# The first feed-forward block with seven half-size products in its up product, and its down product in two passes

**Profile.** How to read it: one execution, slowest core, us unless ns; L and a number is a source line. 1 busy time by engine, 2 the same in 40 slices (tenths; PEclk the granted TensorE clock), 3 DMA queues, 4 the chain that set the end, 5 groups by cost and what they waited for, 6 DMA issues and landing times. The chain is left out here.

```text
span 3216.6 us, 40246 instructions
## 1 busy us (share of the span) xinstructions
PE 2870.1 (89%) x15609; PEld 2465.3 (77%) x15609; DVE 2113.7 (66%) x3148; ACT 1178.8 (37%) x1678; POOL 830.0 (26%) x328
## 2 busy tenths in 40 slices
PE   4989999799999999998669667879998999999996
PEld 3879997697888888877547665779877878877885
DVE  7626774655455454655379886974534677779999
ACT  5424444222222222223256544651422344443331
POOL 1213331213233323342121531212113133322221
PEclk9989998799999999999879778999999999999998
DMA  6733333402111111111222432122111144456442
GB/s 231 262 115 73 73 77 128 159 26 73 40 53 39 53 51 41 51 53 50 63 72 88 134 78 57 45 72 103 40 40 60 55 161 151 159 195 226 150 148 79
DMA packets 133358, 307.53 MB, mean 96 GB/s; under 512 B 55060, under 2 KB 74007, under 8 KB 116935
## 3 DMA queue, kind: packets, MB, share of 16 engines
q1 hardware_dynamic: 128167, 287.82, 26.9%
q10 hardware_dynamic: 4320, 14.29, 1.3%
q0 software_dynamic: 704, 3.15, 0.3%
HBM read 236.14 MB, written 72.23 MB: 96 GB/s over the span
## 5 line engine op out<-in xcount | busy, mean ns | idle before, releaser
L1083 PE MATMUL psum<-h_hi,w_hl 128*128 128x512 f32 x1600 | 495.1, 391 | 8.6 <-POOL w_hl L1072 5.2
L453 PE MATMUL psum<-w_hl,h_hi 128*128 128x256 f32 (+1 forms) x1920 | 357.1, 289 | 28.7 <-POOL w_hl L416 14.5
L1083 PEld LDWEIGHTS psum<-h_hi,w_hl 128*128 128x128 f32 x1600 | 300.5, 188 | 73.2 <-POOL w_hl L1072 6.0
L453 PEld LDWEIGHTS psum<-w_hl,h_hi 128*128 128x128 f32 x1920 | 308.2, 198 | 30.5 <-issue 15.4
L416 POOL TENSOR_TENSOR w_hl<-w_raw,w_hl 128x2048 fp32r<-128x2048 f32 (+2 forms) x40 | 185.2, 4631 | 563.9 <-ACT w_hl L408 563.9
L1083 PE MATMUL psum<-h_lo,w_hl 128*128 128x512 f32 x800 | 312.0, 390 | 0.0
L1423 DVE TENSOR_TENSOR residual<-residual,psum 128x512 f32<-128x512 f32 x176 | 120.2, 687 | 275.1 <-PE psum L1100 275.0
L1072 POOL TENSOR_TENSOR w_hl<-w_raw,w_hl 128x2048 fp32r<-128x2048 f32 x36 | 181.0, 5028 | 441.6 <-ACT w_hl L1066 441.6
L453 PE MATMUL psum<-h_hi,w_hl 128*128 128x512 f32 (+1 forms) x864 | 256.3, 381 | 38.1 <-POOL h_lo L3357 18.7
L453 PE MATMUL psum<-w_hl,h_lo 128*128 128x256 f32 (+1 forms) x960 | 275.9, 287 | 0.0
L453 PEld LDWEIGHTS psum<-h_hi,w_hl 128*128 128x128 f32 x864 | 161.8, 194 | 69.1 <-POOL h_lo L3357 19.1
(11 more groups left out here) (447 smaller groups left out, 6603.6 us busy)
## 6 DMA issues: line engine op xcount, KB each, us to landing
w_raw<-in_w_up SPq DMA_DIRECT2D x38, 1024.0 KB, 5.0
ffn_a_raw<-ffn_operands SPq DMA_DIRECT2D x56, 512.0 KB, 3.8
ffn_operands<-ffn_ro SPq DMA_DIRECT2D x16, 1024.0 KB, 4.7
ffn_w_down<-in_w_down SPq DMA_DIRECT2D x16, 1024.0 KB, 5.9
ada_w<-in_w_ada ACTq DMA_DIRECT2D x26, 512.0 KB, 4.7
w_raw<-in_w_in_T SPq DMA_DIRECT2D x12, 1024.0 KB, 6.6
ffn_operands<-ffn_ro SPq DMA_DIRECT2D x16, 768.0 KB, 3.2
ada_w<-in_w_ada SPq DMA_DIRECT2D x22, 512.0 KB, 5.2
```

The costliest lines, as they stand in the source:

```text
L453: mm = pe.matmul(out, lhs, rhs, start=t == 0 and p == 0, stop=t == KT - 1 and p == 2)
L1083: m = pe.matmul(k.bank[first_bank + b][:, :], w[:, t * CW + f * P:t * CW + (f + 1) * P], h[:, t, half * 512:half * 512 + 512], start=t == ...
```

**Timings so far.**

| | before |
|---|---|
| time, median of 3 runs | 3214.78 us (3214.15 to 3217.57) |
| time of the profiled execution | 3218.41 us |
| its span | 3216.6 us |
| TensorE matmul, busy | 2870.1 us, 89% of the span |
| VectorE, busy | 2113.7 us, 66% |
| ScalarE, busy | 1178.8 us, 37% |
| GpSimd, busy | 830.0 us, 26% |
| granted TensorE clock, mean | 0.942 |

**Reference program.**

```python
D_MODEL, SEQ, D_FF, CONV_WIDTH = 1024, 1024, 2816, 3
h2 = modulate(rms_norm(x, g_norm2[l]), shift2, scale2)
u = causal_depthwise_conv(h2 @ w_up[l], w_conv[l], b_conv[l])     # 1024 x 5632
val, gte = jnp.split(u, 2, axis=-1)
x = x + (1 + gate2[:, None, :]) * ((val * jax.nn.silu(gte)) @ w_down[l])
return rms_norm(x, g_final)
```

**Modification.** Of the 22 up chunks the first three stay as they are. In the other 19 each chunk is cut into halves over the width, over the tokens and over the two channel groups, and made of seven products of 12 matmuls (Strassen's scheme in Winograd's form) in place of eight. The sums of h that it needs are made once, the sums of the weights for each chunk on GpSimd, the sums of the products by VectorE out of PSUM. VectorE also takes the lower halves of the weights, and ScalarE the convolution's third tap. The result of a chunk is stored to HBM. The down product follows after all up chunks, in two passes over 512 tokens each: 11 pairs of chunks are summed in PSUM, weights and stored activations are loaded and split for each pass, and the residual, which is stored to HBM meanwhile and brought back, is added once. The norm of the first 512 tokens is issued during the second pass. Scratch for the residual is shared with the second block. The diff, cut to its core (added lines):

```diff
+    G, PLAIN, H, PAD = NF1, 3, 512, 2
...
+        def weight(s, i, j):
+            return k.w_raw[s][:, :].rearrange("p (t n) -> p t n", t=KT)[:, 4 * i:4 * i + 4, P * j:P * j + P]
+        def up_operand(g, p):
+            s = g % 2
+            return {1: weight(s, 0, 0), 2: weight(s, 1, 0), 3: weight(s, 1, 1), 7: weight(s, 0, 1),
+                    5: blocks(t1[:, :]), 6: blocks(t2[:, :]), 4: blocks(t4[:, :])}[p]
+        nth = lambda g, p: 7 * (g - PLAIN) + UP_ORDER.index(p)
+        slot = lambda n: ring[(n + 6) % 8]
...
+                def up(g, p):
+                    n, at = nth(g, p), 4 * (g % 2)
+                    pe.wait_ge(low_done, n + 1)
+                    if g == PLAIN and p in (5, 6, 3, 7):
+                        pe.wait_ge(s_lo, {5: 1, 6: 2, 3: 3, 7: 4}[p])
+                    bank = at + {1: 0, 6: 1, 5: 2, 7: 3, 2: 0, 3: 1, 4: 2}[p]
+                    old, here = 7 * (g - 2 - PLAIN), 7 * (g - PLAIN)
+                    if p == 2:
+                        pe.wait_ge(act_out, g - PLAIN + 1)
+                    elif p in (3, 4):
+                        pe.wait_ge(dve_out, here + {3: U2, 4: V5}[p])
+                    elif p == 1 and g < PLAIN + 2:
+                        pe.wait_ge(up_out, 4 * (g - 1))
+                    else:
+                        reached(pe, dve_out, old + {1: C11, 6: C12, 5: C21, 7: C22}[p])
+                    o_hi, o_lo = (blocks(slot(n)[:, i, :]) for i in range(2))
+                    h_hi, h_lo = A[p]
+                    for t in range(4):
+                        for m, (w, h) in enumerate(((o_hi, h_hi), (o_lo, h_hi), (o_hi, h_lo))):
+                            mm = pe.matmul(k.bank[bank][:, :], w[:, t, :], h[:, t, :],
+                                           start=t == 0 and m == 0, stop=t == 3 and m == 2)
+                    mm.then_inc(prod, 1)
...
+                def down(n, tile):
+                    pair = n % J
+                    for half in range(2):
+                        for f in range(2):
+                            for m, (i, j) in enumerate(((0, 0), (1, 0), (0, 1))):
+                                mm = pe.matmul(k.bank[2 * tile + half][:, :], a_set[n % 3][:, j, f, tile * P:(tile + 1) * P],
+                                               w_set[n % 3][:, i, f, half * H:half * H + H],
+                                               start=pair == 0 and f == 0 and m == 0, stop=pair == J - 1 and f == 1 and m == 2)
+                        if pair == J - 1:
+                            mm.then_inc(bank_mm, 1)
+                    if tile == 3 and pair < J - 1:
+                        mm.then_inc(pair_mm, 1)
...
+                for half in range(2):
+                    for pair in range(J - 2):
+                        n = half * J + pair
...
+                def taps(g):
+                    if g < PLAIN:
+                        act.wait_ge(up_out, 4 * g + 4)
+                    else:
+                        act.wait_ge(dve_out, 7 * (g - PLAIN) + C21)
+                    reached(act, mult, g)
+                    for i in range(2):
+                        act.activation(u[:, i, :], raw[:, i, PAD:PAD + S], ACT.Identity, scale=cw[:, g, i, 2:3],
+                                       bias=cw[:, g, i, 3:4]).then_inc(tapped, 1)
...
+                def h_upper(p, m):
+                    act.wait_ge(s_sum, m)
+                    if p == 7:
+                        act.wait_ge(up_mm, 4 * PLAIN)
+                    act.activation(A[p][0], full[p], ACT.Copy).then_inc(s_hi, 1)
...
+                for g in range(PLAIN, G):
+                    upper(g + 1, 1)
+                    taps(g - 1)
+                    first_sum(g)
+                    upper(g + 1, 6)
+                    upper(g + 1, 5)
+                    silu(g - 1)
+                    upper(g + 1, 7)
+                    upper(g + 1, 2)
+                    upper(g + 1, 3)
+                    upper(g + 1, 4)
...
+                def w_sums(g):
+                    s, at = g % 2, 4 * (g - PLAIN)
+                    pool.wait_ge(raw_in[s], 16 * ((g - PLAIN) // 2 + 1))
+                    reached(pool, low_done, 7 * (g - PLAIN))
+                    pool.tensor_tensor(blocks(t1[:, :]), weight(s, 0, 1), weight(s, 0, 0), ALU.subtract).then_inc(t_done, 1)
+                    pool.wait_ge(t_done, at + 1)
+                    pool.tensor_tensor(weight(s, 0, 1), weight(s, 1, 1), weight(s, 0, 1), ALU.subtract)\
+                        .then_inc(t_done, 1)
+                    pool.tensor_tensor(blocks(t2[:, :]), weight(s, 1, 1), blocks(t1[:, :]), ALU.subtract)\
+                        .then_inc(t_done, 1)
+                    pool.wait_ge(t_done, at + 3)
+                    pool.tensor_tensor(blocks(t4[:, :]), weight(s, 1, 0), blocks(t2[:, :]), ALU.subtract)\
+                        .then_inc(t_done, 1)
...
+                def lower(g, p):
+                    if g < G:
+                        n = nth(g, p)
+                        dve.wait_ge(op_hi, n + 1)
+                        dve.tensor_tensor(blocks(slot(n)[:, 1, :]), up_operand(g, p),
+                                          blocks(slot(n)[:, 0, :]).bitcast(F), ALU.subtract).then_inc(low_done, 1)
+                def corner(g, what):
+                    bank, base = 4 * (g % 2), 7 * (g - PLAIN)
+                    at = lambda i, j: raw[:, i, PAD + H * j:PAD + H * j + H]
+                    p, b, to, add = {U2: (6, 1, u2[:, :], u1), V5: (5, 2, v[:, :], u2), W: (7, 3, u2[:, :], u2),
+                                     C22: (7, 3, at(1, 1), v), C11: (2, 0, at(0, 0), u1), C12: (3, 1, at(1, 0), v),
+                                     C21: (4, 2, at(0, 1), u2)}[what]
+                    dve.wait_ge(prod, nth(g, p) + 1)
+                    if what == U2:
+                        dve.wait_ge(act_out, g - PLAIN + 1)
+                        reached(dve, dve_out, base)
+                    elif what in (V5, W):
+                        dve.wait_ge(dve_out, base + what - 1)
+                    else:
+                        dve.wait_ge(dve_out, base + W)
+                        dve.wait_ge(conved, 2 * g)
+                    dve.tensor_tensor(to, k.bank[bank + b][:, :], add[:, :], ALU.add).then_inc(dve_out, 1)
+                def conv_steps(g):
                     for j in (1, 0):
+                        for i in range(2):
+                            if j:
+                                dve.wait_ge(tapped, 2 * g + i + 1)
+                            else:
+                                dve.wait_ge(partly, 2 * g + i + 1)
+                            dve.scalar_tensor_tensor(out=u[:, i, :], in0=raw[:, i, j:j + S], scalar=cw[:, g, i, j:j + 1],
+                                                     in1=u[:, i, :], op0=ALU.mult, op1=ALU.add)\
+                               .then_inc(partly if j else conved, 1)
+                def times_silu(g):
+                    dve.wait_ge(silued, g + 1)
+                    reached(dve, stored[g % 2], 16 * (g // 2))
+                    dve.tensor_tensor(a[g % 2][:, :], u[:, 0, :], u[:, 1, :], ALU.mult).then_inc(mult, 1)
...
+                def w_lower(n):
+                    dve.wait_ge(w_hi, n + 1)
+                    dve.tensor_tensor(w_set[n % 3][:, 1, :, :], w_raw[n % 3][:, :, :],
+                                      w_set[n % 3][:, 0, :, :].bitcast(F), ALU.subtract).then_inc(w_lo, 1)
+                def a_lower(n):
+                    dve.wait_ge(a_hi, n + 1)
+                    dve.tensor_tensor(a_set[n % 3][:, 1, :, :], a_raw[n % 3][:, :, :],
+                                      a_set[n % 3][:, 0, :, :].bitcast(F), ALU.subtract).then_inc(a_lo, 1)
...
+                stepped(dve.tensor_tensor(full[5], q4(hh, 1, 0), q4(hh, 1, 1), ALU.add))
+                stepped(dve.tensor_tensor(full[5], full[5], q4(hl, 1, 0), ALU.add))
+                dve.tensor_tensor(full[5], full[5], q4(hl, 1, 1), ALU.add).then_inc(s_sum, 1)
+                stepped(dve.tensor_tensor(full[7], q4(hh, 0, 0), q4(hh, 1, 0), ALU.subtract))
+                stepped(dve.tensor_tensor(full[7], full[7], q4(hl, 0, 0), ALU.add))
+                dve.tensor_tensor(full[7], full[7], q4(hl, 1, 0), ALU.subtract).then_inc(s_sum, 1)
+                h_lower(5, 1)
+                dve.wait_ge(s_sum, 2)
+                dve.wait_ge(x_saved, 64)
+                stepped(dve.tensor_tensor(full[6], q4(hh, 1, 1), full[7], ALU.subtract))
+                dve.tensor_tensor(full[6], full[6], q4(hl, 1, 1), ALU.add).then_inc(s_sum, 1)
+                dve.wait_ge(s_sum, 3)
+                stepped(dve.tensor_tensor(full[3], q4(hh, 0, 1), full[6], ALU.subtract))
+                dve.tensor_tensor(full[3], full[3], q4(hl, 0, 1), ALU.add).then_inc(s_sum, 1)
+                h_lower(6, 2)
+                dve.wait_ge(padded, 1)
+                dve.wait_ge(conv_in, 16)
+                conv_steps(0)
+                dve.wait_ge(s_sum, 4)
+                h_lower(3, 3)
+                times_silu(0)
```

(251 more changed lines are left out.)

325 lines of the change are left out of this document (142 added, 183 removed).

**Outcome.** Run time went down by 1.5%.

The changed kernel takes 3167.26 us (median of 4 runs, 3163.54 to 3170.96), beside 3216.18 us for the kernel before in the same set: 49 us less, a ratio of 0.9847 with a 95% interval of 0.983 to 0.9864. The forecast was 3197 us.

The account below looks back on a forecast made before the run. The prediction took TensorE to bound the first feed-forward block before, and VectorE the changed chunks after. From 3215 us it took 18 for the chunks and 6 for the block's end, and added 6 for h sums and turn: 3197 us, range 3163 to 3224.

Parts of the forecast that it names:

- TensorE as the limit before: First feed-forward block, kernel before: TensorE busy for all of a steady 100 us, 0.226 us a matmul; VectorE busy for 56.
- the size of the removal: 19 of 22 up chunks: 84 matmuls for 96 takes 51 us from TensorE; a chunk falls from 21.7 to 19.0 us.
- The down product stayed TensorE's too: Down product: VectorE is asked for about 6 us in each 10.8 us unit, so TensorE remains its limit.
- VectorE taking over as the limit: Changed up chunks: VectorE needs 20.7 us each, TensorE waits 1.7 us in each, and the gain is 18 us instead of 51.
- the product with the gate: VectorE's work in each changed up chunk: one product with the gate, taken at 1.23 us.
- The four taps: VectorE's work in each changed up chunk: four convolution steps at 2.12 us, 8.5 us in all.
- The seven sums out of PSUM and seven lower halves: VectorE, each changed up chunk: seven sums at 0.69 us (4.8) and seven lower halves at 0.7 to 0.87 (4.9 to 6.1).
- a wait on ScalarE's first tap and for gaps: VectorE, each changed up chunk: about 0.8 us for waiting behind the last sum and for gaps between instructions.
- VectorE close behind TensorE: Changed up chunks: VectorE's work, estimated at 20.7 us a chunk, against 19.0 us for TensorE.
- GpSimd's sums lengthening VectorE's chunk: Strongest other side: VectorE's up chunk lengthens to 22.3 us, time 3227 us; slower by over 0.2% had chance 0.16.
- The end of the block: End of the first block: the down product's second pass hides half of the final norm, giving back 6 of 18 us idle.
- its turns: First block: the sums of h, the last waiting for the plain chunks, and the turn from up to down cost about 6 us.

**Why the prediction was wrong, and where it was right.**

**The main cause.** The 49 us are the 228 matmuls that the seven-product scheme leaves out, and the rest of the change sums to nothing. With 228 matmuls put back into the 19 changed chunks of the up product (the first product's twelve issued twice in each) and all else left as in the changed kernel, the time was 3214.7 us, 1.0001 of the kernel before (0.9989 to 1.0012), and the block, from its first up matmul to the first 128 x 200 matmul behind it, took 829.9 us for the 829.8 of before.

**TensorE as the limit before, and the size of the removal: right.** 19 chunks x 12 matmuls x 0.226 us is 51 us. The trace after shows 0.228 us a matmul and 19.1 to 19.2 us a chunk, forecast at 19.0, for the 21.7 of before, with TensorE busy for the whole of a steady stretch. The down product stayed TensorE's too, as forecast: from 1194 to 1413.9 us of the span TensorE was busy throughout, VectorE for 133.6 of the 219.9 us.

**VectorE taking over as the limit, at 20.7 us a chunk, which was to leave 18 us of the 51: wrong.** This step failed; the time fell, as forecast, but not by the path forecast. (The 18 us is 19 x 0.97; with the 1.0 us that the forecast writes it would be 19.) VectorE's chunk was mis-sized. Where the changed kernel's VectorE waited for nothing, right behind the turn to seven products, its chunk was 18.40 us; with one and with three VectorE instructions more per chunk, which kept it busy for 99 of 100 us, the chunk was 19.67 and 22.17 us, and less those instructions 18.4 to 18.5. All are below TensorE's 19.1, so TensorE went on setting the pace. The chunk of 18.40 us, from start to start, holds 7.9 us of taps where 8.5 were forecast, 9.4 us of sums out of PSUM and lower halves for 9.7 to 10.9, 1.1 us of the product with the gate for 1.23, and next to no waiting for 0.8. No one term makes the error:

- The four taps (VectorE's two steps of the convolution, for two groups of channels) were taken at 2.12 us, 8.5 in all. That was a mean over two kinds: 1.28 us in the median, and up to 5.65 while GpSimd had a tensor instruction running. They took 6.84 us in the changed kernel's steady stretch, 7.97 where VectorE waited for nothing, and 4.86 with GpSimd's sums moved away. What looked like the instruction's price was a price of the company it ran in, and the change replaced that company: lower halves of 2,048 elements a partition on GpSimd, 4.6 us each when undisturbed, gave way to sums of 512 at 1.3. That the old mean came near what the taps cost a full VectorE beside the new sums, 2.05 us with one more instruction per chunk, was luck; the term is off by 0.6 us.
- The seven sums out of PSUM and seven lower halves were added up by durations, 0.69 and 0.70 to 0.87 us. In the timeline, instructions of 0.68 us that follow each other start 0.60 us apart, 1.1 us less over the 14; one lower half, beside GpSimd's sums, lasts 1.46 and takes 0.8 of that back.
- 0.8 us a chunk for a wait on ScalarE's first tap and for gaps hardly exists: the idle time ahead of the taps is 0.8 us over all 88.

Of four taps in the kernel before, each with two SBUF inputs, the first began 0.05 us ahead of an instruction of GpSimd, lasted 1.28 us, and GpSimd's, 4.62 us when undisturbed, lasted 5.69; the second tap lasted 5.63 us. The Trainium skill states in "SBUF — State Buffer", section "SBUF: two separate sides", that VectorE and GpSimd share one pair of ports, held for a whole instruction by whichever starts first, against a VectorE instruction with two SBUF inputs. The trace agrees.

**VectorE close behind TensorE: right in kind.** The forecast's danger was real. With 3.7 us more VectorE work per chunk the chunk grew to 22.17 us and the time to 3221.1 us, 1.0023 of the kernel before: the whole gain lost. Even 1.2 us more cost 7 us. The change lies 0.6 to 0.7 us a chunk from that limit.

**GpSimd's sums lengthening VectorE's chunk past the 21.7 us it replaces: the mechanism is there, not the size.** The four sums of weights that GpSimd makes for each chunk cost VectorE 2.6 us in the steady stretch, by longer taps and one longer lower half, and 3.9 us where it waited for nothing (taps 7.97 us for 4.87, a lower half 1.46 for 0.69), still for a chunk of 18.40 us and not 22.3. Made by VectorE itself they took 2.66 us; it was then busy for 90 of 100 us in place of 91, and the time was 3164.3 us, the same as the changed kernel's 3167.3. So that part of the change brings nothing. The Trainium skill says so of work shifted between these two engines, in "Perfetto Trace Analysis", section "Optimizing Scalar/DVE Operations": it "might not help". Here it did not.

**The end of the block, 6 us back, and its turns, 6 us lost: both too small by themselves, and they cancel.** The end got 10.4 us shorter, from the last down matmul to the first 128 x 200 matmul (94.9 to 84.5 us). TensorE's idle time in it fell by 7.9 us (17.5 to 9.6), as its wait of 9.6 us for the norm's last step is gone; the other 2.6 us are shorter busy time for about as many matmuls (77.4 to 74.9 us), at a mean granted clock of 0.97 for 0.92. The turns lost 9.6 us in the first seven-product chunks and about 8 at the start of the down product, where VectorE waited for the loads of the down weights; the products of the kernel before had 10.4 us of idle TensorE themselves (724.5 busy of 734.9 us), beside 15.9 after, so net of that the turns cost 5.5 us, near the forecast 6. With the 228 matmuls put back the products took 744.0 us, 9.1 more than before, and the end 85.9, 9.0 less: these terms and the two passes of the down product sum to nothing within 0.12% of the time. What the two passes are worth by themselves no run shows. They took work off VectorE: its additions to the residual in this block were 176 before, 120.2 us, and are 16 now, 10.7 us.

**What to carry to other kernels.**

Read a group's median beside its mean before using it as a price: if they differ, look at what ran beside the long ones, since the change may take that away or put something else in its place. Here neither was the price afterwards: a tap's mean was 2.12 us and its median 1.28, and the changed kernel paid 1.7 to 2.0. Add up a busy engine by the starts of its instructions and not by their durations. And to learn how near the second engine is, fill it: the length of a chunk with a few harmless instructions added, less those, is its true demand. Its busy time understated that here as long as it still waited: 17.4 us of a chunk in the steady stretch, where the demand was 18.4.

**What the hardware showed that was not expected.**

- VectorE's demand depends on its own waiting: in the changed kernel, 91% busy, its four taps took 6.84 us; full, they took 7.98 beside the same four sums on GpSimd. In the changed kernel the first of these sums, 1.29 us, began in a wait of VectorE of 1.38 us; on a full VectorE there is no such wait.
- The granted TensorE clock was lower in stretches in which TensorE waited: 1.00 in the steady stretches of the changed kernel, 0.97 and 0.95 where three more VectorE instructions per chunk left TensorE idle for 8 and 10 of 100 us, and 0.76 in the 10 us of the turn to the down product in which it was busy for 3.1.
